# A seventh load buffer in place of the fourth split half piece, in an eight-core two-layer trunk

## The chip, the cores and the metric

The kernel runs on all 8 cores of one Trainium2 chip. The cores work on different tokens and exchange nothing. The metric is the device time of the slowest core in microseconds (us); lower is better.

## What is computed

Two pre-norm residual layers over 512 tokens of width 2048, all in float32. Layer 0 is stick-breaking attention with 16 heads of 128, layer 1 a gated short convolution of width 3. Both gate their branch with a SiLU path before the output projection.

```python
def rmsnorm(x, g): return x * lax.rsqrt(jnp.mean(x * x, axis=-1, keepdims=True) + EPS) * g

def stick_breaking_mixer(xn, w_in, w_out):
    q, k, v, gate = jnp.split(xn @ w_in, 4, axis=-1)
    ...                                    # scores, log_sigmoid, reverse cumsum, exp, weighted sum of v
    return (o * jax.nn.silu(gate)) @ w_out

def short_conv_mixer(xn, w_in, conv_w, conv_b, w_out):
    b_gate, c_gate, u, gate = jnp.split(xn @ w_in, 4, axis=-1)
    y = causal_conv3(c_gate * u, conv_w) + conv_b
    return (b_gate * y * jax.nn.silu(gate)) @ w_out

for i in range(2): x = x + mixer_i(rmsnorm(x, norm_g[i]), ...)
```

## The kernel before

Each core owns 64 of the 512 tokens (four blocks of 16, with 2 halo tokens before each, so 72 columns, `Q`). It needs every weight matrix in full, so it loads 160 tiles of 1 MB (128 partitions by 8 KB) from memory, in the order that `load_order` (L115) fixes, on one queue, SP's. The order is cut into these stages: queries (16 wide pieces), scores (16 `k` tiles), native gates (8 `g` tiles), the weighing loop (16 `v` tiles, mixed with the 8 pieces of the wide gates and with the first pieces of what follows), the output projection of layer 0 (16 pieces, `W_OUT0`), the input projections of layer 1 (8 stages of 4 wide pieces and 4 native tiles, `W_IN1`), and the output projection of layer 1 (16 pieces, `W_OUT1`).

**Load buffers.** `ring` holds `SLOTS` = 6 tiles. After the weighing loop has begun, `late_ring` (8 tiles, in the room of x, each free once the loop has passed two of its 16 steps) and two last tiles join it. A load goes to the slot that the order gives it. SP works the list strictly in order (L346 to L366): before each load it waits until the former tenant of that slot is used up (`wait_used`, L328). For a wide piece that is the DVE operation that has split its second half (`w_lo`), for `k`, `g`, `v` and native tiles the TensorE work that read it. While SP waits for one slot, no later load is issued, whatever slots are free.

**Split half pieces.** A wide piece is not multiplied as it lands. Each half (128 x 1024) is split into a high part by ACT (`w_high`, L388) and a low part by DVE (`low_part`, L300), in one of `SPLITS` = 4 pairs of buffers, `wh` and `wl`. ACT may write half n once TensorE has used half n - `SPLITS` (L393). TensorE waits for `w_lo` and uses a half in 6 matrix products (`wide`, L953) or, in layer 1 and in `W_OUT1`, in 4 (`wide_own`, L969).

**Where splits stand.** The order of each engine is written out by hand. In the weighing loop over `kt`, ACT runs `w_high(HALVES * W_GATE + SPLITS + kt)`, then two `u_scale`; DVE runs `w_low` of the same half, `u_scale`, `add_last`, and at `kt == 8` also `gate_copy(0)`, which needs TensorE's transposes after step 7. The first four gate halves are split in the score stage (at `kt` 14 and 15), so that the loop's last four splits are the first four halves of `W_OUT0`. TensorE runs `weighted_x(kt)` (L1104) and then `output_tiles(kt - 1)` (L1131), which waits for `v` tile kt - 1 and also multiplies gate half kt + 1.

In what follows v4 is `v` tile 4, ot(4) is `output_tiles(4)`, wx(4) is `weighted_x(4)`, and piece (4,3) is wide piece 3 of wide block 4. Blocks 4 and 5 are the wide gates, block 6 begins `W_OUT0`, block 10 `W_IN1`, block 18 `W_OUT1`.

Of the kernel before, what the change touches and what calls it, by code (L numbers as in the profile page):

```python
# [28 lines left out]
KT = D // P  # L29
# [13 lines left out]
GROUP = 4  # L43
# [18 lines left out]
HALVES = 2 * PIECES  # L62
PART = PIECE // 2
PART_KT = KT // HALVES
SLOTS = 6
LATE_SLOTS = HALVES
LAST_SLOTS = 2
LATE_KT = KT // LATE_SLOTS
SPLITS = 4
AHEAD = range(SPLITS)  # L70
BEHIND = range(SPLITS, HALVES)
WIDE_GATES = 2
NATIVE_GATES = GROUPS - WIDE_GATES
# [4 lines left out]
W_GATE = W_Q + GROUPS  # L78
W_OUT0 = W_GATE + WIDE_GATES
# [35 lines left out]
def load_order():  # L115

    def wide(w):
        return [("wide", w, piece) for piece in range(PIECES)]

    def natives(stage):  # L120
        return [("n", stage, i) for i in range(GROUP)]

    early = [what for w in range(W_Q, W_GATE) for what in wide(w)]
    gates = [what for w in range(W_GATE, W_OUT0) for what in wide(w)]
    for kt in range(KT):
        early += [("k", kt, 0)] + (gates[0:2] if kt == KT - 3 else [])
    early += [("g", i, 0) for i in range(GROUP * NATIVE_GATES)] + gates[2:4]

    late = [what for w in range(W_OUT0, W_IN1) for what in wide(w)]
    for stage in range(STAGES * (D // WIDE)):  # L130
        own, native = wide(W_IN1 + stage), natives(stage)
        late += own + native if stage == 0 else [what for pair in zip(own, native) for what in pair]
    late += [what for w in range(W_OUT1, W_END) for what in wide(w)]

    order = [(what, n % SLOTS) for n, what in enumerate(early)]
    first = len(order)
    taken = 0
    for kt in range(KT):
        if kt >= 2 and kt % 2 == 0 and kt // 2 + 3 < len(gates):
            order.append((gates[kt // 2 + 3], (first + taken) % SLOTS))  # L140
            taken += 1
        if kt >= 4 and kt % 2 == 0:
            order.append((late.pop(0), SLOTS + kt // 2 - 2))
        order.append((("v", kt, 0), (first + taken) % SLOTS))
        taken += 1
    ring = [(first + taken + n) % SLOTS for n in range(SLOTS)]
    cycle = [ring[0], ring[1], SLOTS + 6, ring[2], ring[3], SLOTS + 7, SLOTS + LATE_SLOTS, ring[4], ring[5],
             SLOTS + LATE_SLOTS + 1] + [SLOTS + n for n in range(6)]
    return order + [(what, cycle[n % len(cycle)]) for n, what in enumerate(late)]

# [7 lines left out]
def wait(engine, semaphore, value):  # L158

    if value > 0:  # L160
        engine.wait_ge(semaphore, value)
# [7 lines left out]
def trunk(nc, x_k, x_d, x_q, x_own, mask_in, params, w_wide, w_k, w_v, w_g, w_n, out):  # L169
    with ExitStack() as ctx:  # L170
        def sb(name, shape, dt=F32, at=ctx):
            return at.enter_context(nc.sbuf_tensor(name, shape, dt))
# [4 lines left out]
        ring = sb("ring", [P, SLOTS, PIECE])  # L177
        wh = sb("w_high", [P, SPLITS, PART], F32R)
        wl = sb("w_low", [P, SPLITS, PART], F32R)
        with ExitStack() as layer0:  # L180
# [115 lines left out]
        def wait_landed(engine, what):  # L296
            n = LOAD_OF[what]
            engine.wait_ge(landed[SLOT_OF[n]], 16 * (len(BEFORE[n]) + 1))

        def low_part(engine, n, w, i):  # L300
            return engine.tensor_tensor(wl[:, n % SPLITS, :], raw_part(w, i), wh[:, n % SPLITS, :].bitcast(F32), ALU.subtract)  # L301

        def raw_part(w, i):
            return slot(("wide", w, i // 2))[:, PART * (i % 2):PART * (i % 2 + 1)]
# [82 lines left out]
        def _(act):  # L387
            def w_high(n):  # L388

                w, i = divmod(n, HALVES)  # L390
                if i % 2 == 0:
                    wait_landed(act, ("wide", w, i // 2))
                wait(act, w_used, n - SPLITS + 1)  # L393
                nc.scalar.copy(wh[:, n % SPLITS, :], raw_part(w, i)).then_inc(w_hi, 1)  # L394
# [29 lines left out]
            def tokens_square(t):  # L424

                act.wait_ge(xd_landed[t], 16)
                nc.scalar.activation(x_split[:, :, 0, t, :], x_raw(t), ACT.Square, accum_out=ssq_t[:, t:t + 1]).then_inc(tokens_squared, 1)
# [62 lines left out]
            w_high(2)  # L490
            w_high(3)
            act.dma_start(mask[:, :], mask_in).then_inc(mask_landed, 16)
            for n in range(SPLITS, HALVES):
                w_high(n)
            root(0, Q, 1)
            for n in range(HALVES, HALVES * GROUPS):
# [6 lines left out]
            for kt in range(KT):  # L503
                if kt + 1 < KT:
                    qp_high(kt + 1, 0)
                    qp_high(kt + 1, 1)
                if kt + 2 < KT:
                    xk_high(kt + 2)
                if kt + 1 < KT:
                    qp_high(kt + 1, 2)  # L510
                if SQUARES_AT <= kt < SQUARES_AT + TB:
                    tokens_square(kt - SQUARES_AT)
                if kt == SQUARES_AT + TB:
                    root(1, P, TB)
                if HALVES_AT <= kt < HALVES_AT + TB:
                    tokens_high(kt - HALVES_AT)
                if kt >= KT - 2:
                    w_high(HALVES * W_GATE + 2 * (kt - KT + 2))
                    w_high(HALVES * W_GATE + 2 * (kt - KT + 2) + 1)
            softplus_abs(0)  # L520
            softplus_exp(0)
            softplus_abs(1)
# [10 lines left out]
            native_silu(1)  # L533
            for kt in range(KT):

                w_high(HALVES * W_GATE + SPLITS + kt)
                u_scale(kt, 0)
                u_scale(kt, 2)
                if kt == 7:
                    gate_silu(0)  # L540
                    act.dma_start(x1[0:Q, :], x_own).then_inc(own_landed, 16)
                if kt == KT - 1:
                    gate_silu(1)
# [30 lines left out]

            for w in range(W_OUT0, W_END):
                for i in range(HALVES):
                    if w > W_OUT0 or i >= SPLITS:
                        w_high(HALVES * w + i)
                    if W_OUT0 < w <= W_IN1 and i == 3:
                        x1_square(w - W_OUT0 - 1)  # L580
                    if W_OUT0 < w <= W_IN1 and i == (6 if w < W_IN1 else 4):
                        x1_high(w - W_OUT0 - 1)
                    if w == W_IN1 and i == 7:
                        root(2, Q, 1)
                    if W_IN1 < w <= W_OUT1:

                        j, stage = divmod(w - W_IN1 - 1, STAGES)
                        if i == 3:
                            move_low(STAGES * j + stage, w - 1, BANKS_OWN[stage])
                            if stage == C:  # L590
                                c_copy(j)
                        if stage == GATE and i == 6:
                            gate1_silu(j)

                        if stage == GATE and j > 0 and i == 1:
                            f_high(j - 1)
                        if w == W_OUT1 and i == 5:
                            f_high(j)
                    if w > W_OUT1 and i == 3:
                        m = w - W_OUT1 - 1  # L600
                        move_low(2 * D // WIDE + m, w - 1, BANKS_OUT1[m])
# [3 lines left out]
        def _(dve):  # L605
            def w_low(n):
                dve.wait_ge(w_hi, n + 1)
                low_part(nc.vector, n, *divmod(n, HALVES)).then_inc(w_lo, 1)
# [162 lines left out]
            for kt in range(KT):  # L771
                if kt + 1 < KT:
                    qp_low(kt + 1, 0)
                    qp_low(kt + 1, 1)
                if kt + 2 < KT:
                    xk_low(kt + 2)
                if kt + 1 < KT:
                    qp_low(kt + 1, 2)
                if kt == SQUARES_AT + TB:
                    dve.wait_ge(tokens_squared, TB)  # L780
                    inverse_rms(1, ssq_t[:, :], rs_t[:, :])
                if HALVES_AT <= kt < HALVES_AT + TB:
                    tokens_low(kt - HALVES_AT)
                if kt >= KT - 2:
                    w_low(HALVES * W_GATE + 2 * (kt - KT + 2))
                    w_low(HALVES * W_GATE + 2 * (kt - KT + 2) + 1)
            dve.wait_ge(mask_landed, 16)
            dve.wait_ge(scored, KT)
            for chunk in Z_CHUNKS[GROUPS:] + Z_CHUNKS[0:GROUPS]:
# [14 lines left out]
            gate_scale(1)  # L804
            for kt in range(KT):

                w_low(HALVES * W_GATE + SPLITS + kt)
                u_scale(kt, 1)
                add_last(kt)
                if kt == 8:  # L810
                    gate_copy(0)
# [88 lines left out]

            for w in range(W_OUT0, W_END):
                for i in range(HALVES):
                    if w > W_OUT0 or i >= SPLITS:
                        w_low(HALVES * w + i)
                    if W_OUT0 < w <= W_IN1:
                        m = w - W_OUT0 - 1
# [398 lines left out]
```

## Time and profile before

| | us |
|---|---|
| median of 3 runs (lowest, highest) | 645.69 (645.65, 734.97) |
| profiled execution, its own time | 649.27 |
| its span, slowest core | 647.6 |
| spans of the other cores | 644.2 to 646.9 |
| median of the cores of die 0, of die 1 | 646.4, 644.9 |

The profile shows the slowest core, core 0. "Busy" is the time in which an engine has an instruction running. A wait is put down to the engine that released it last. PE is TensorE, PEld its weight loads, DVE VectorE, ACT ScalarE, SPq the issuing of loads. The granted clock is 1.00 at the higher of TensorE's two levels and 0.50 at the lower one.

### The profile page before, as it was taken

The page shows a single profiled execution, that of the slowest core. Times are in us where ns is not written, and L with a number is a line of the kernel's source. Part 1 is how long each engine was busy: PE and PEld are TensorE (multiplying, and loading weights), DVE is VectorE, ACT ScalarE, POOL GpSimd, SP SyncE. Part 2 cuts the span into 40 slices and gives each one's busy share as a digit, 9 for nine tenths or more (in the row PEclk, how much of TensorE's full clock was granted, in tenths as well). Part 3 has the DMA queues.
Part 4 walks back from the last instruction along what each step waited for, and adds up shares of the span by engine and source line. Part 5 has one row for each costly group of instructions (what it writes and reads, how often), then busy time and mean ns, then how long its engine had stood idle before and what let it go on. Part 6 is the DMA issues. An engine that isn't in the chain of part 4 may idle for free.

```text
span 647.6 us, 10132 instructions; the slowest of 8 cores (644.2 to 647.6 us)
## 1 busy us (share of the span) xinstructions
PE 623.1 (96%) x4366; PEld 552.6 (85%) x4366; DVE 340.5 (53%) x446; ACT 294.8 (46%) x354; POOL 1.2 (0%) x9
## 2 busy tenths in 40 slices
PE   6999999999999999999999999999999999999785
PEld 5655999999999999998999965689999999998553
DVE  4787433355464242222322379973664654554996
ACT  4664325545438242222222277753444444244574
POOL 0000000000000000000000000000000000000000
PEclk8899999999999999999999999999999999999699
DMA  8999999776329851789979599999999999999993
GB/s 251 327 336 335 315 309 320 191 176 215 132 72 306 278 190 42 231 249 275 306 243 300 183 309 336 340 333 335 337 325 333 334 341 348 320 329 345 332 343 113
DMA packets 30591, 178.65 MB, mean 276 GB/s; under 512 B 3212, under 2 KB 7436, under 8 KB 9996
## 3 DMA queue, kind: packets, MB, share of 16 engines
q1 hardware_dynamic: 30176, 177.29, 84.7%
q10 hardware_dynamic: 372, 0.73, 0.4%
q8 instruction: 34, 0.56, 0.4%
q14 instruction: 9, 0.07, 0.0%
HBM read 177.48 MB, written 0.52 MB: 275 GB/s over the span
## 4 chain that ended last, share of the span: by engine, by line
PE 69%; DMA 19%; DVE 6%; ACT 3%; SPq 1%; issue 1%; ACTq 0%; DVEq 0%
PE ps L963 14%; DMA late_ring<-w_wide 11%; PE ps L1057 10%; PE ps L1162 10%; PE ps L1119 9%; DMA ring<-w_wide 9%; PE ps L1038 8%; PE ps L1138 8%; PE ps L976 6%; DVE w_low L301 4%; PE ps L1085 2%; PE ps L1073 1%; ACT w_high L394 1%; SPq L358 1%; ACT softplus_sb L441 0%
## 5 line engine op out<-in xcount | busy, mean ns | idle before, releaser
L301 DVE TENSOR_TENSOR w_low<-ring,w_high 128x1024 fp32r<-128x1024 f32 x94 | 112.4, 1219 | 79.7 <-ACT w_high L394 79.6
L394 ACT CAST w_high<-ring 128x1024 fp32r<-128x1024 f32 x94 | 95.5, 1046 | 88.0 <-PE ps L963 42.9
L301 DVE TENSOR_TENSOR w_low<-late_ring,w_high 128x1024 fp32r<-128x1024 f32 x66 | 78.5, 1220 | 50.1 <-ACT w_high L394 50.0
L394 ACT CAST w_high<-late_ring 128x1024 fp32r<-128x1024 f32 x66 | 66.9, 1046 | 65.6 <-PE ps L976 32.8
L1057 PE MATMUL ps<-qp,x_halves 128*128 128x288 f32 (+2 forms) x528 | 78.3, 297 | 0.0
L1138 PEld LDWEIGHTS ps<-u,ring 128*128 128x128 f32 x512 | 68.6, 191 | 3.0
L1057 PEld LDWEIGHTS ps<-qp,x_halves 128*128 128x128 f32 x528 | 69.1, 190 | 0.1
L1138 PE MATMUL ps<-u,ring 128*128 128x72 f32 x512 | 66.9, 266 | 0.0
L1119 PE MATMUL ps<-a,x_split 128*128 128x180 f32 (+5 forms) x432 | 63.3, 303 | 0.0
L665 DVE SCALAR_TENSOR_TENSOR qp<-ps,prm,qp 128x360 fp32r<-128x360 f32 (+1 forms) x48 | 29.6, 618 | 63.8 <-ACT qp L421 63.8
L1038 PE MATMUL ps<-q_scaled,ring 128*128 128x72 f32 x512 | 62.8, 271 | 0.1
L1038 PEld LDWEIGHTS ps<-q_scaled,ring 128*128 128x128 f32 x512 | 61.8, 192 | 0.4 <-issue 0.2
L1119 PEld LDWEIGHTS ps<-a,x_split 128*128 128x128 f32 x432 | 60.9, 190 | 1.3 <-ACT u L472 0.3
L421 ACT ACTIVATE qp<-ps,prm 128x360 fp32r<-128x360 f32 (+1 forms) x48 | 27.9, 582 | 71.3 <-PE ps L1038 71.3
L1162 PEld LDWEIGHTS ps<-x_gained,late_ring 128*128 128x128 f32 x480 | 55.7, 192 | 1.2
L1162 PE MATMUL ps<-x_gained,late_ring 128*128 128x72 f32 x480 | 55.2, 274 | 0.0
L976 PE MATMUL ps<-w_high,x_split 128*128 128x512 f32 x128 | 53.3, 416 | 0.7 <-DVE w_low L301 0.7
L976 PE MATMUL ps<-w_low,x_split 128*128 128x512 f32 x128 | 50.3, 393 | 0.0
L1162 PEld LDWEIGHTS ps<-x_gained,ring 128*128 128x128 f32 x416 | 48.2, 192 | 0.9
L963 PE MATMUL ps<-w_high,xq_high 128*72 128x512 f32 x96 | 40.6, 423 | 7.8 <-DVE w_low L301 6.7
L1162 PE MATMUL ps<-x_gained,ring 128*128 128x72 f32 x416 | 47.9, 274 | 0.0
L963 PE MATMUL ps<-w_high,xq_low 128*72 128x512 f32 x96 | 40.0, 417 | 0.0
(131 smaller groups left out, 720.6 us busy)
## 6 DMA issues: line engine op xcount, KB each, us to landing
ring<-w_wide SPq DMA_DIRECT2D x47, 1024.0 KB, 15.7
late_ring<-w_wide SPq DMA_DIRECT2D x33, 1024.0 KB, 23.0
ring<-w_k SPq DMA_DIRECT2D x16, 1024.0 KB, 14.3
ring<-w_v SPq DMA_DIRECT2D x16, 1024.0 KB, 13.6
late_ring<-w_n SPq DMA_DIRECT2D x15, 1024.0 KB, 24.5
ring<-w_n SPq DMA_DIRECT2D x13, 1024.0 KB, 23.3
ring<-w_g SPq DMA_DIRECT2D x8, 1024.0 KB, 10.1
last_a<-w_wide SPq DMA_DIRECT2D x6, 1024.0 KB, 28.3
```

The source lines that it names most:

```text
L301: return engine.tensor_tensor(wl[:, n % SPLITS, :], raw_part(w, i), wh[:, n % SPLITS, :].bitcast(F32), ALU.subtract)
L394: nc.scalar.copy(wh[:, n % SPLITS, :], raw_part(w, i)).then_inc(w_hi, 1)
L421: nc.scalar.activation(qp[:, kt % 2, 0, columns], ps[:, BANKS_QP[unit % 2], 0:width], ACT.Copy, scale=prm[:, G_AT + kt:G_AT + kt + 1]).the ...
L665: nc.vector.scalar_tensor_tensor(qp[:, kt % 2, 1, columns], ps[:, BANKS_QP[unit % 2], 0:width], prm[:, G_AT + kt:G_AT + kt + 1], qp[:, kt ...
L963: last = nc.tensor.matmul(ps[0:Q, bank, :], (xs_low if product == 1 else xs_high)[:, kt, :], (wl if product == 2 else wh)[:, n % SPLITS, c ...
L976: last = nc.tensor.matmul(ps[0:2 * OWN, bank, :], xs[:, kt, :], part[:, n % SPLITS, WIDE * k:WIDE * (k + 1)], start=kt == 0 and part is wh ...
L1038: last = nc.tensor.matmul(ps[:, BANKS_QP[unit % 2], Q * (h - h0):Q * (h - h0 + 1)], slot(("k", kt, 0))[:, P * h:P * (h + 1)], q_s[:, h, :] ...
L1057: last = nc.tensor.matmul(by_head(z_bank(t, h0, h1, bank, c0), h1 - h0), x, q[:, h0:h1, Q - SEEN[t]:Q], start=kt == 0 and product == 0 and ...
L1085: last = nc.tensor.matmul(ps[:, BANKS_NG[j], Q * (i % GROUP):Q * (i % GROUP + 1)], weights[:, kt, :], xq[:, kt, :], start=kt == 0, stop=kt ...
L1119: nc.tensor.matmul(to, xl if product == 1 else xh, by_head(a_[:, int(product == 2), z_columns(t, h0, h1)], h1 - h0), start=t == TB - 2 and ...
L1138: last = nc.tensor.matmul(ps[:, BANK_O + c, Q * (h - h0):Q * (h - h0 + 1)], slot(("v", kt, 0))[:, P * h:P * (h + 1)], u[:, kt % 2, Q * h:Q ...
L1162: last = nc.tensor.matmul(ps[:, BANKS_NATIVE[stage % STAGES], Q * i:Q * (i + 1)], weights[:, kt, :], x1g[:, kt, :], start=kt == 0, stop=kt ...
```

## The change

`SLOTS` becomes 7 and `SPLITS` 3. The 8 KB a partition that a pair of split buffers takes become the seventh slot of `ring`. A new constant `EARLY_SPLITS` = 2 says how many halves of a later block are split ahead (it was `SPLITS`, so 4): two gate halves in the score stage, and two halves of `W_OUT0` in the weighing loop. The second gate piece is therefore loaded after the `g` tiles rather than before `k` tile 14, and the cycle of late slots is 17 long instead of 16.

```diff
-SLOTS = 6
+SLOTS = 7
...
-SPLITS = 4
+SPLITS = 3
+EARLY_SPLITS = 2
...
-        early += [("k", kt, 0)] + (gates[0:2] if kt == KT - 3 else [])
-    early += [("g", i, 0) for i in range(GROUP * NATIVE_GATES)] + gates[2:4]
+        early += [("k", kt, 0)] + (gates[0:1] if kt == KT - 3 else [])
+    early += [("g", i, 0) for i in range(GROUP * NATIVE_GATES)] + gates[1:4]
...
-    cycle = [ring[0], ring[1], SLOTS + 6, ring[2], ring[3], SLOTS + 7, SLOTS + LATE_SLOTS, ring[4], ring[5],
+    cycle = [ring[0], ring[1], ring[2], SLOTS + 6, ring[3], ring[4], SLOTS + 7, SLOTS + LATE_SLOTS, ring[5], ring[6],
...
-                if kt >= KT - 2:
-                    w_high(HALVES * W_GATE + 2 * (kt - KT + 2))
-                    w_high(HALVES * W_GATE + 2 * (kt - KT + 2) + 1)
+                if kt == KT - 2:
+                    w_high(HALVES * W_GATE)
+                    w_high(HALVES * W_GATE + 1)
...
-                w_high(HALVES * W_GATE + SPLITS + kt)
+                w_high(HALVES * W_GATE + EARLY_SPLITS + kt)
...
-                    if w > W_OUT0 or i >= SPLITS:
+                    if w > W_OUT0 or i >= EARLY_SPLITS:
                         w_high(HALVES * w + i)
```

DVE's list of `w_low` changes in the same three places. By the order that the two lists give, the slot of v4 was last held by v0 and is now last held by gate piece (4,3); that of v6 by v2, now by (5,0); that of v8 by v4, now by (5,1).

## Rows read from the trace of the kernel before

**Rows 1.** The page, busy time of TensorE over the whole span:
```profile
PE 623.1 (96%) x4366; PEld 552.6 (85%) x4366; DVE 340.5 (53%) x446; ACT 294.8 (46%) x354; POOL 1.2 (0%) x9
```

**Rows 2.** Busy time by stretch: us, engines, granted clock, DMA share, GB/s:
```profile
224.00:368.00 144.00, 142.89 (x1095) 137.70 (x1094) 41.60 (x53) 41.48 (x57) 0.00 (x0) 1.00 0.70 219
372.00:592.00 220.00, 219.00 (x1476) 188.40 (x1475) 135.38 (x181) 109.60 (x128) 0.00 (x0) 1.00 1.00 333
604.00:612.00 8.00, 7.01 (x17) 4.78 (x16) 7.01 (x9) 5.25 (x6) 0.00 (x0) 0.50 1.00 342
```

**Rows 3.** Waits of SP: for whom, us in total, times, longest:
```profile
SPq L358 <- DVE w_low L301: 206.0, 47, 19.1
```

**Rows 4.** Timeline of SP, weighing loop: start, us, operation:
```profile
254.90 0.33 SPq L358 DMA_DIRECT2D ring<-w_wide  x1
...
255.75 2.15 SPq L358 DMA_DIRECT2D ring<-w_v  x2
272.63 0.33 SPq L358 DMA_DIRECT2D ring<-w_wide  x1
```

**Rows 5.** L358 in short windows: one load each, and its time to landing:
```profile
L358 SPq DMA_DIRECT2D ring<-w_wide x1: 328/328/328, 254.9 to 254.9; - x1
...
DMA to landing us min/median/max: 8.4/8.4/8.4
...
L358 SPq DMA_DIRECT2D ring<-w_wide x1: 328/328/328, 290.3 to 290.3; - x1
...
DMA to landing us min/median/max: 7.1/7.1/7.1
...
L358 SPq DMA_DIRECT2D ring<-w_v x1: 328/328/328, 327.4 to 327.4; - x1
...
DMA to landing us min/median/max: 5.9/5.9/5.9
```

**Rows 6.** Timeline of ACT, DVE and TensorE from wx(4) to ot(4):
```profile
265.62 1.07 ACT L472 ACTIVATE u<-ps,prm 128x432 f32<-128x432 f32 x2 [3.08 <-PE ps L990]
270.29 1.05 ACT L394 CAST w_high<-ring 128x1024 fp32r<-128x1024 f32 x1 [3.60 <-PE ps L963]
...
271.38 1.23 DVE L301 TENSOR_TENSOR w_low<-ring,w_high 128x1024 fp32r<-128x1024 f32 x1 [4.13 <-ACT w_high L394]
...
274.28 0.78 PE L1138 MATMUL ps<-u,ring 128*128 128x72 f32 x6
```

**Rows 7.** Timeline of DVE and TensorE between wx(8) and ot(8):
```profile
307.32 0.46 DVE L727 COPY gates_t<-ps 128x288 f32<-128x288 f32 x1 [3.31 <-PE ps L983]
...
311.35 0.78 PE L1138 MATMUL ps<-u,ring 128*128 128x72 f32 x6
```

**Rows 8.** Waits of TensorE from 224 to 592 us, the longest of them:
```profile
PE ps L963 <- ACT gate L478: 1.1, 1, 1.1
```

**Rows 9.** TensorE's first long wait (timeline), and its clock afterwards (by stretch):
```profile
11.38 0.42 PE L963 MATMUL ps<-w_high,xq_high 128*72 128x512 f32 x1 [4.05 <-DVE w_low L301]
...
12.00:13.00 1.00, 1.00 (x5) 0.54 0.98 336
...
15.00:16.00 1.00, 1.00 (x8) 0.75 0.92 270
```

**Rows 10.** Start of `W_OUT0`: the chain's piece, then ACT and DVE:
```profile
372.02 16.69 PE ps L963 x72
...
374.26 3.07 ACT L394 CAST w_high<-late_ring 128x1024 fp32r<-128x1024 f32 x3
...
375.34 4.63 DVE L301 TENSOR_TENSOR w_low<-late_ring,w_high 128x1024 fp32r<-128x1024 f32 x4 [0.42 <-ACT w_high L394]
```

**Rows 11.** Timeline of DVE at the step from `W_OUT0` to `W_IN1`:
```profile
417.85 0.69 DVE L821 TENSOR_TENSOR x<-ps,x 72x512 f32<-72x512 f32 x1 [0.48 <-PE ps L963]
```

**Rows 12.** `W_OUT1`: DVE's first and last of 26 splits, ACT's last wait:
```profile
606.89 5.82 DVE L301 TENSOR_TENSOR w_low<-late_ring,w_high 128x1024 fp32r<-128x1024 f32 x5 [0.52 <-ACT w_high L394]
...
639.39 2.34 DVE L301 TENSOR_TENSOR w_low<-last_u,w_high 128x1024 fp32r<-128x1024 f32 x2
...
638.05 2.00 ACT L394 CAST w_high<-last_u 128x1024 fp32r<-128x1024 f32 x2 [0.47 <-DMA last_u<-w_wide]
```

**Rows 13.** Timeline, end of the scores, and TensorE's wait after softplus:
```profile
186.33 4.63 DVE L301 TENSOR_TENSOR w_low<-ring,w_high 128x1024 fp32r<-128x1024 f32 x4 [0.35 <-ACT w_high L394]
...
209.18 0.74 PE L1073 MATMUL ps<-a,later 128*128 128x288 f32 x4 [0.79 <-DVE a L686]
```

More of the change, by code:

```diff
@@ L492, in _ @@
             act.dma_start(mask[:, :], mask_in).then_inc(mask_landed, 16)
-            for n in range(SPLITS, HALVES):
+            for n in range(4, HALVES):
                 w_high(n)
@@ L783, in _ @@
                     tokens_low(kt - HALVES_AT)
-                if kt >= KT - 2:
-                    w_low(HALVES * W_GATE + 2 * (kt - KT + 2))
-                    w_low(HALVES * W_GATE + 2 * (kt - KT + 2) + 1)
+                if kt == KT - 2:
+                    w_low(HALVES * W_GATE)
+                    w_low(HALVES * W_GATE + 1)
             dve.wait_ge(mask_landed, 16)
@@ L805, in _ @@
             for kt in range(KT):
-                w_low(HALVES * W_GATE + SPLITS + kt)
+                w_low(HALVES * W_GATE + EARLY_SPLITS + kt)
                 u_scale(kt, 1)
@@ L902, in _ @@
                 for i in range(HALVES):
-                    if w > W_OUT0 or i >= SPLITS:
+                    if w > W_OUT0 or i >= EARLY_SPLITS:
                         w_low(HALVES * w + i)
```

## The prediction, made before the changed kernel ran

> **What bounds the kernel now.** The page comes first: TensorE is busy 96% of the span, the other engines about half [rows 1]. The busy time by stretch says where that could hide another limit. In the weighing loop TensorE is full and the DMA engines are not (0.70, 219 GB/s); from 372 to 592 us both are full [rows 2]. At 333 GB/s one load of 1.049 MB takes 1.049 / 0.333 = 3.15 us. After 592 us TensorE thins out and DMA stays full, and the last wait of ACT is one for a load [rows 12]. So the chain of the end is DMA, up to there it is TensorE, and the two meet at about 592 us.
>
> The waits of SP show what holds loads back: 206 us of waiting for a DVE split, the longest 19.1 us [rows 3]. The timeline of SP shows its form in the weighing loop: nothing for 17.7 us, then a burst of four, released by the second split of a gate piece [rows 4]. TensorE's own waits there come to almost nothing [rows 8], since each `v` tile is issued long before its use: the burst after 255.75 us brings v4, which ot(4) reads at 274.28 [rows 4, 6].
>
> **The change, part by part.** The intended gain is one more load in flight. Where the end is bound by DMA it can be worth one load, 3.15 us, and no more. But the slot of v4, v6 and v8 now belongs to a gate piece before them, and the gate pieces are split later, because only two halves are ahead.
>
> *v4.* It waits for the second half of (4,3), which is now split at `kt` = 5 instead of 3. ACT takes it up after `u_scale(4)`: 265.62 + 1.07 = 266.69, `w_high` 1.05 to 267.75, `w_low` 1.23 to 269.0 [rows 6]. TensorE has by then used the half three before, so the third buffer costs nothing here. SP issues v4 at 269.05, 13.3 us later than before. The first load of a burst took 7.1 to 8.4 us to land, a load without others behind it 5.9 [rows 5]. v4 heads a burst of four; I take 7.7, the middle of the first two. It lands at 276.75, and ot(4) wants it at 274.3 [rows 6]: TensorE stalls 2.4 us (bounds 0.6 with 5.9, 3.1 with 8.4). Behind it stands all of TensorE's work; there is no other cover, as the loop runs without gaps.
>
> *v6.* The same by the pattern (two steps of 8.86 us later: 274.48 - 265.62), for (5,0) at `kt` = 7: 2.4 us. TensorE already waits 1.1 us in ot(6) for the first gate's SiLU [rows 8], and that wait is inside the new one. Net 1.2 (bounds 0 and 2.0).
>
> *v8.* It waits for the second half of (5,1), at `kt` = 9. On DVE this split stands behind `gate_copy(0)`, which ends at 307.32 + 0.46 = 307.8 [rows 7]. Then 1.23 for the split and 7.7 for the landing: 316.7, where ot(8) wants v8 at 311.35 [rows 7]. Stall 5.4 us (bounds 3.6 and 6.1). v5, v7 and v9 follow in the same bursts one load later and are wanted 8.9 us later; v10 and up have over 10 us in hand.
>
> *Clock.* After a wait of 4.05 us the clock stood at its lower level (1.2 GHz) from about 12.5 to 15.3 us [rows 9]. Lost work there: 0.46 + 0.5 + 0.5 + 0.25 = 1.7 us. The stall of v8 is longer. I take 1.3 (bounds 0 and 1.7; the 8 us and more at 0.50 after 604 us [rows 2] are a rival below).
>
> *Landing, by the skill.* The rows say 5.9 to 8.4 us per load [rows 5]. The Trainium skill, "DMA: Bandwidth & Descriptors", section "Anatomy of one DMA — SWDGE (gpsimd) path", fits 2.0 us plus bytes over 436 GB/s, which is 4.4 us for 1 MB; it is a fit for another issuing path, and the trace disagrees. By that estimate v4 and v6 would be in time, v8 2.1 us late, and the total 651.
>
> *Start of `W_OUT0`.* Four halves used to be ready, now two. TensorE takes 16.69 / 12 = 1.39 us a half [rows 10] and wants the third at 372.02 + 2.78 = 374.8. ACT can begin it at 374.26, DVE at 375.34, done about 376.5 [rows 10]. Stall 1.7.
>
> *Three buffers in `W_OUT0`.* From the end of one half to the start of the half three later: ACT 1.05, DVE 1.23, about 0.3 between them, 2.6 us, against two halves of TensorE, 2.78. It just holds. DVE's other work on x1 (0.69 at 417.85 [rows 11], and two shorter ones per block) meets only 0.2 us of slack, where four buffers had 1.6. I take 0.4 (bounds 0 and 2).
>
> *Step to `W_IN1`.* `x1_add(3)` stands behind the split of (10,0)'s second half. That half was ready before 417.85 [rows 11]; with three buffers it needs the last but one half of `W_OUT0` used, so it ends about 1.1 us later and the DVE chain there with it. TensorE is released by that chain: 1.1. In the rest of `W_IN1` natives of 3.5 us separate the pairs, so a third buffer suffices: 0.
>
> *`W_OUT1`.* DVE splits 26 halves and adds three outputs from 606.89 to 641.73 with 1.5 us of waits [rows 12], so DVE is nearly the bound. With three buffers the loop split, product (1.3 with its release), cast, split takes 3.65 us for three halves, 1.22 each against DVE's own 1.14: 26 x 0.08 = 2.1 us more, and about 1 more while the clock is low. Against it, the loads are no longer late: -1.5 us of waits, and the chain before 606.89 loses about 1.0 us of waiting for loads. Sum +0.3 (bounds -2.5 and +3).
>
> *Scores.* Two splits fewer stand before the masking; DVE's four end at 190.96, just after the last score. TensorE's wait of 0.79 [rows 13] may shrink: -0.3 (bounds -0.8 and 0).
>
> *The gain.* The loop ends 2.4 + 1.2 + 5.4 + 1.3 = 10.3 us later, and its slots come free later with it. One load more in flight takes 3.15 off for DMA, and the late split of (5,3), in whose slot v14 goes, gives back about 1.3 of that: the last load lands some 8.5 us later than before. DVE, 13 us late, asks for it after that. The extra load is hidden behind the TensorE and DVE chain: 0.
>
> **Sum:** 2.4 + 1.2 + 5.4 + 1.3 + 1.7 + 0.4 + 1.1 + 0.3 - 0.3 = 13.5 us. The profiled execution took 649.27 (span 647.6 and 1.7 around it), so it would take 662.8; it stands 3.6 above the median of the runs. On the median 645.69 that is 659.2, rounded to 659.
>
> **Rivals.**
>
> *Short landings.* With 5.9 us for all three, as the load at 327.4 took [rows 5], the stalls are 0.6, 0 and 3.6, and no clock falls: in sum 0.6 + 3.6 + 1.7 + 0.4 + 1.1 + 0.3 - 0.3 = 7.4, so 653. For it: a lone load did so. Against: each of the three heads a burst. The page's fit named above would push further this way.
>
> *The other side: one load ahead, nothing late.* If the `v` tiles are in time, because the splits run earlier than I place them, and TensorE reaches 592 us no later than now, then the DMA chain decides and ends 3.15 us sooner: 642.5. It decides as soon as all stalls together stay under about 1 us, since at 592 TensorE and DMA already meet. For it: DMA at 1.00 to the end [rows 2]. Against: the slots of v4, v6, v8.
>
> *No effect.* Fewer halves ahead hold one load buffer longer each, so what is buffered ahead stays 18 MB (16 + 2 before, 17 + 1 after), and nothing is late: 645.7.
>
> *A low clock that stays.* After the stalls the clock stays low as long as after 604 us, about 10 us [rows 2], costing 5 instead of 1.3 in the loop, and three buffers at 1.87 us a half cost 3 more in `W_OUT1`: 666.
>
> **Chances.** The sum 0.53, own range 655 to 663; short landings 0.16; one load ahead 0.12; no effect 0.07; low clock 0.12. The range 649 to 667 leaves out the two cases without stalls, 0.19. About 2%, 13 us, is what a measurement here can tell from no change; 2% over is 658.6. Of the sum's 0.53 some 0.33 lie above it, with the low clock 0.45 for slower; faster by 2% needs 632.8 or less, which no case reaches: 0.02; within 2% the rest, 0.53.
>
> **What would show it.** TensorE waiting for `ring<-w_v` three times, about 2, 2 and 5 us, at ot(4), ot(6), ot(8) (274, 294 and 316 us), the 1.1 us wait for the gate gone; v4 issued near 269 us; a wait of about 1.7 us for `w_low` two halves into `W_OUT0`; ACT in `W_OUT1` waiting for TensorE instead of DMA. The forecast is wrong if the `v` tiles land in time, or if the last `W_IN1` product ends at 595 us as now.

## The result, and the profile after

| | before | after |
|---|---|---|
| median, us | 645.67 | 666.9 |
| lowest, us | 645.43 | 664.86 |
| profiled execution, us | 649.27 | 666.85 |
| span of the slowest core (core 0 in both) | 647.6 | 665.1 |
| spans of the other cores | 644.2 to 646.9 | 653.6 to 662.4 |

The ratio after to before is 1.0324, 95% interval [1.0303, 1.0344]: slower, by 21 us. The forecast was 659.0 with a range of 649 to 667, so the time lies at the range's upper edge. The verdict is the one that I gave 0.45, not the one that I gave 0.53. Executions in which one die ran far longer at a lower clock (734.97 us for one of the kernel before, and the profiled one of kept_busy_v8 below) are left out of every ratio and of the table of stages.

The page's line on the engines, core 0, as in [rows 1]:

```profile
PE 633.6 (95%) x4366; PEld 558.9 (84%) x4366; DVE 342.8 (52%) x446; ACT 295.2 (44%) x354; POOL 1.2 (0%) x9
```

TensorE is busy 10.5 us longer, with the same 4366 products. The rows below show a product of one form at 0.43 us where the granted clock is 1.00 and at 0.68 us where it is 0.50, so the clock has part in this. The stretches beside those of [rows 2] (length, busy times, granted clock, DMA share, GB/s; the last three are finer):

```profile
224.00:368.00 144.00, 136.96 (x995) 130.99 (x994) 38.11 (x48) 35.83 (x52) 0.00 (x0) 0.95 0.58 194
384.00:604.00 220.00, 216.84 (x1440) 183.88 (x1438) 137.94 (x183) 112.38 (x130) 0.00 (x0) 0.99 1.00 339
...
276.00:282.00 6.00, 6.00 (x37) 5.58 (x37) 1.22 (x1) 0.07 (x1) 0.00 (x0) 0.72 0.96 283
...
318.00:328.00 10.00, 9.04 (x39) 8.46 (x40) 0.00 (x1) 0.00 (x0) 0.00 (x0) 0.50 0.80 305
...
390.00:394.00 4.00, 4.00 (x12) 2.26 (x12) 2.11 (x2) 1.67 (x2) 0.00 (x0) 0.62 0.99 340
```

The weighing loop has 7 us of TensorE idle and two stretches at a lower clock (276 to 282 us and 318 to 328 us); a third lies at the start of `W_OUT0` (390 to 394 us). The waits of TensorE from 240 to 640 us (for whom, us in total, times, longest) name the idle time; beside [rows 8], the wait for the gate's SiLU is gone:

```profile
PE ps L1139 <- DMA ring<-w_v: 7.0, 3, 4.3
PE ps L977 <- DVE w_low L302: 5.5, 8, 1.6
PE ps L964 <- DVE w_low L302: 1.9, 1, 1.9
```

The timeline of SP in the loop, beside [rows 4], and the landing time of v4 and v8, the first loads of their bursts, on core 0, then of v4 (the shorter of the two) on core 5:

```profile
268.50 1.08 SPq L359 DMA_DIRECT2D ring<-w_v  x2
...
289.50 0.80 SPq L359 DMA_DIRECT2D ring<-w_v  x2
...
312.13 0.81 SPq L359 DMA_DIRECT2D ring<-w_v  x2
```

```profile
L359 SPq DMA_DIRECT2D ring<-w_v x1: 327/327/327, 268.5 to 268.5; - x1
...
DMA to landing us min/median/max: 6.9/6.9/6.9
...
L359 SPq DMA_DIRECT2D ring<-w_v x1: 328/328/328, 312.1 to 312.1; - x1
...
DMA to landing us min/median/max: 6.8/6.8/6.8
...
L359 SPq DMA_DIRECT2D ring<-w_v x2: 327/328/328, 266.8 to 267.6; - x2
DMA to landing us min/median/max: 5.0/6.1/7.1
```

v4 is issued at 268.50 and TensorE takes it up at 268.5 + 6.9 = 275.4. The timeline of TensorE (start, us, operation, idle time before it and what ended it):

```profile
275.44 0.89 PE L1139 MATMUL ps<-u,ring 128*128 128x72 f32 x6 [1.42 <-DMA ring<-w_v]
276.13 0.43 PE L964 MATMUL ps<-w_high,xq_high 128*72 128x512 f32 x1
...
277.01 0.68 PE L964 MATMUL ps<-w_high,xq_low 128*72 128x512 f32 x1
...
280.92 0.43 PE L964 MATMUL ps<-w_high,xq_low 128*72 128x512 f32 x1
...
296.41 0.89 PE L1139 MATMUL ps<-u,ring 128*128 128x72 f32 x6 [1.37 <-DMA ring<-w_v]
...
318.96 1.55 PE L1139 MATMUL ps<-u,ring 128*128 128x72 f32 x6 [4.26 <-DMA ring<-w_v]
...
327.47 0.68 PE L964 MATMUL ps<-w_low,xq_high 128*72 128x512 f32 x1
...
388.76 0.42 PE L964 MATMUL ps<-w_high,y_high 128*72 128x512 f32 x1 [1.91 <-DVE w_low L302]
```

A gate product of 0.43 us shows the higher level of the clock (2.4 GHz), one of 0.68 us the lower (1.2 GHz). After the idle 1.42 us the products become slow 1.5 us later and stay so for some 4 us; after the next, 1.37 us, none does; after 4.26 us they are slow at once, up to 328 us. The last row is the third half of `W_OUT0`; behind it the clock falls once more (0.62 from 390 to 394 us).

Where the time went, stage by stage, from the starts of TensorE's first products of each stage and the ends of the last native product and of the last low split:

| us | loop | `W_OUT0` | `W_IN1` | `W_OUT1` |
|---|---|---|---|---|
| before, core 0 | 142.8 | 45.8 | 177.6 | 46.5 |
| after, core 0 | 155.2 | 50.0 | 178.4 | 47.0 |
| after, core 5 | 147.0 | 48.5 | 178.3 | 47.1 |

On core 0 that is +12.4, +4.2, +0.8 and +0.5, less 0.4 before the loop: 17.5 us, the difference of the spans. On cores 2 to 7, whose granted clock is 1.00 all through `W_OUT0`, that stage takes 48.4 or 48.5 us with the same wait of 1.9 us; the 1.5 us more of cores 0 and 1 are the clock. The loop is 70% of the 17.5 us, and of its 12.4 us only 1.42 + 1.37 + 4.26 - 1.1 (the gate's wait, absorbed) = 5.95 are idle time. The other 6.5 are products at the lower clock.

### The profile page after: what moved, and what is told of

It reads as the page before. It is cut to its first block, busy times and chain, and to the rows that moved or that the text cites. A ratio compares the mean times of both kernels' runs of the same rounds, so it can differ in the third digit from the quotient of the medians.

```text
span 665.1 us, 10132 instructions; the slowest of 8 cores (653.6 to 665.1 us)
## 1 busy us (share of the span) xinstructions
PE 633.6 (95%) x4366; PEld 558.9 (84%) x4366; DVE 342.8 (52%) x446; ACT 295.2 (44%) x354; POOL 1.2 (0%) x9
## 4 chain that ended last, share of the span: by engine, by line
PE 82%; DVE 8%; ACT 4%; DMA 4%; issue 1%; SPq 0%; DVEq 0%; ACTq 0%
PE ps L1163 17%; PE ps L964 16%; PE ps L977 11%; PE ps L1058 10%; PE ps L1039 8%; PE ps L1120 7%; PE ps L1139 7%; DVE w_low L302 5%; DMA ring<-w_v 3%; ACT w_high L395 2%; PE ps L1086 2%; DMA ring<-w_wide 1%; PE ps L1074 1%; PE ps L984 1%; ACT softplus_sb L442 0%
## 5 line engine op out<-in xcount | busy, mean ns | idle before, releaser
L302 DVE TENSOR_TENSOR w_low<-ring,w_high 128x1024 fp32r<-128x1024 f32 x100 | 121.1, 1222 | 50.7 <-ACT w_high L395 49.7
L395 ACT CAST w_high<-ring 128x1024 fp32r<-128x1024 f32 x100 | 103.9, 1048 | 56.8 <-PE ps L977 34.7
L302 DVE TENSOR_TENSOR w_low<-late_ring,w_high 128x1024 fp32r<-128x1024 f32 x62 | 74.7, 1220 | 38.7 <-ACT w_high L395 38.0
L395 ACT CAST w_high<-late_ring 128x1024 fp32r<-128x1024 f32 x62 | 64.0, 1048 | 61.7 <-PE ps L977 55.2
L1139 PEld LDWEIGHTS ps<-u,ring 128*128 128x128 f32 x512 | 73.7, 203 | 11.2 <-DMA ring<-w_v 7.7
L1139 PE MATMUL ps<-u,ring 128*128 128x72 f32 x512 | 71.6, 279 | 7.0 <-DMA ring<-w_v 7.0
L473 ACT ACTIVATE u<-ps,prm 128x432 f32<-128x432 f32 (+1 forms) x32 | 17.1, 586 | 114.8 <-PE ps L991 114.8
L1163 PEld LDWEIGHTS ps<-x_gained,late_ring 128*128 128x128 f32 x512 | 59.4, 192 | 1.2
L1163 PE MATMUL ps<-x_gained,late_ring 128*128 128x72 f32 x512 | 58.9, 274 | 0.0
L715 DVE TENSOR_SCALAR u<-ps,prm 128x360 f32<-128x360 f32 x16 | 9.5, 593 | 91.4 <-PE ps L991 91.4
L1163 PEld LDWEIGHTS ps<-x_gained,ring 128*128 128x128 f32 x416 | 48.4, 192 | 1.0
```

Source lines behind the costliest of these rows:

```text
L473: nc.scalar.activation(u[:, kt % 2, columns], ps[:, BANK_U + c, 0:width], ACT.Copy, scale=prm[:, G_AT + kt:G_AT + kt + 1]).then_inc(u_act, 1)
L1139: last = nc.tensor.matmul(ps[:, BANK_O + c, Q * (h - h0):Q * (h - h0 + 1)], slot(("v", kt, 0))[:, P * h:P * (h + 1)], u[:, kt % 2, Q * h:Q ...
L1163: last = nc.tensor.matmul(ps[:, BANKS_NATIVE[stage % STAGES], Q * i:Q * (i + 1)], weights[:, kt, :], x1g[:, kt, :], start=kt == 0, stop=kt ...
```

## The experiments

Theory 1: v4, v6 and v8 are late because of the slot they wait for, TensorE stands, and its clock falls behind each stall. Theory 2: three pairs of split buffers are the cost, wherever splits are used. A third question is what the seventh load buffer brings. The ratio of a run is to the kernel before on the same chip, whose medians there were 648.6 to 651.0. Stages are those of the slowest core of the profiled execution:

| | ratio, 95% interval | loop | `W_OUT0` | `W_IN1` | `W_OUT1` |
|---|---|---|---|---|---|
| changed_again | 1.0266 [1.0217, 1.0315] | 153.2 | 50.0 | 178.4 | 47.0 |
| slots_redealt | 1.0098 [1.0082, 1.0114] | 142.8 | 51.4 | 178.4 | 47.4 |
| three_ahead | 1.0080 [1.0064, 1.0096] | 143.0 | 49.1 | 178.4 | 46.8 |
| late_v | 1.0442 [1.0393, 1.0491] | 170.4 | 48.3 | 177.6 | 43.3 |
| late_v8 | 1.0128 [1.0110, 1.0145] | 152.5 | 45.8 | 177.6 | 46.0 |
| kept_busy | 1.0204 [1.0186, 1.0223] | 149.4 | 52.2 | 178.2 | 47.3 |
| kept_busy_v8 | 1.0213 [1.0182, 1.0243] | | | | |
| splits_only | 1.0797 [1.0777, 1.0818] | 187.1 | 50.1 | 178.4 | 46.9 |
| three_ahead_six | 1.0348 [1.0324, 1.0373] | 163.5 | 47.1 | 178.4 | 47.4 |
| six_in_time | 1.0069 [1.0054, 1.0084] | 143.0 | 49.8 | 178.3 | 47.1 |
| three_in_use | 1.0068 [1.0048, 1.0088] | 142.8 | 50.8 | 178.2 | 46.7 |
| out1_busy | 1.0018 [1.0006, 1.0031] | 142.8 | 45.8 | 177.6 | 47.8 |

**slots_redealt: the tenancy undone.** The splits stay as in the change.

```diff
+    behind = {("v", 4, 0): ("v", 0, 0), ("v", 5, 0): ("v", 1, 0), ("wide", 5, 2): ("wide", 4, 3), ("v", 6, 0): ("v", 2, 0),
+              ("v", 7, 0): ("v", 3, 0), ("wide", 5, 3): ("wide", 5, 0), ("v", 8, 0): ("v", 4, 0), ("v", 9, 0): ("v", 5, 0),
...
+        return dict(order)[behind[what]] if what in behind else (first + taken) % SLOTS
...
-        order.append((("v", kt, 0), (first + taken) % SLOTS))
+        order.append((("v", kt, 0), next_slot(("v", kt, 0))))
```

> The changed kernel with only the tenancy of the seven load buffers re-dealt in the weighing loop: v4, v6 and v8 take the buffers of v0, v2 and v4 (free once their product is done) instead of those of gate pieces (4,3), (5,0) and (5,1). Splits, their order and the three buffers of halves stay. Theory 1 (the v tiles come late because their buffer waits for a late gate split, and the lower clock follows those stalls): no TensorE wait for a v tile, no clock at 0.50 between 240 and 372 us, the 12 us by which kt 15 is late on core 0 vanish, the start of W_OUT0 and what follows stay: 654.5 us (651 to 657). Theory 2 (three buffers of halves couple TensorE, ACT and DVE too tightly everywhere): the time stays at 663 or more. If one more load in flight were also worth its 3 us, 651.

TensorE's waits from 240 to 640 us, core 0:

```profile
PE ps L985 <- DVE w_low L310: 7.2, 10, 1.6
PE ps L972 <- DVE w_low L310: 1.9, 1, 1.9
PE ps L972 <- ACT gate L487: 1.1, 1, 1.1
```

No wait for a `v` tile is left, the gate's wait is back, and the loop takes the 142.8 us of before. 655.13 us, where 654.5 was expected; but the kernel before took 648.8 on this chip and not 645.7, so by the ratio it is 1.0098 against an expected 1.0136. Against theory 2: about two thirds of the loss is gone with three buffers in place.

**three_ahead: the splits moved back.** A third gate half ahead brings every later split forward by one step.

```diff
-EARLY_SPLITS = 2
+EARLY_SPLITS = 3
             native_silu(1)
+            w_high(HALVES * W_GATE + 2)
             for kt in range(KT):
...
             gate_scale(1)
+            w_low(HALVES * W_GATE + 2)
             for kt in range(KT):
```

> The changed kernel with a third half of the first gate split before the weighing loop, so that every later split, and with it the release of each gate piece's buffer, comes one step of 8.9 us earlier; seven load buffers and three of halves as in the changed kernel. Theory 1: v4, v6, v8 in time, no lower clock, start of W_OUT0 nearly without wait (three halves ready); what is left of the 21 us is the step to W_IN1 and the tight ring in W_OUT0, some 2 to 3 us: 648 us (645 to 650). Theory 2 (a ring of three is the cost): 655 or more. If the seventh load buffer is worth one load where nothing is late: 643 to 645.

The loop is in time here too (143.0) and the start of `W_OUT0` waits 0.5 instead of 1.9 us. But the ratio, 1.0080, lies over the 0.999 to 1.007 that the 645 to 650 of theory 1 come to (654.12 us over 648.8 for the kernel before on this chip): what is lost after the loop had been put too low, and nothing of a gain by the seventh load buffer is to be seen. Theory 2's "655 or more" is a ratio of 1.014, and that is not reached either.

**late_v and late_v8: the delay alone, in the kernel before.** `LATE_V` is {4: 42, 6: 44, 8: 46} in the first, {8: 46} in the second; the wait stands ahead of the load.

```diff
+                if what[0] == "v" and what[1] in LATE_V:
+                    sp.wait_ge(w_lo, LATE_V[what[1]])
                 sp.dma_start(slot(what), source(what)).then_inc(landed[SLOT_OF[n]], 16)
```

> The kernel before with nothing changed but three waits of SyncE: the loads of v4, v6 and v8 go out only after the gate halves 41, 43 and 45 are split low, which is where the change puts them. Theory 1: stalls of about 1.4, 1.4 and 4.3 us less the 1.1 us wait for the gate, and the lower clock behind them: 656 to 659 us, of which 4 to 6 us are clock. Rival (the clock is not tied to these stalls): 651 to 653 and no clock at 0.50 in the loop. Theory 2 (the ring of three does it): under 648.

> The kernel before with one wait more on SyncE: v8 goes out only after gate half 45 is split low, at about 309 us, where the change puts it too. Theory 1: one stall of 2.3 us on the cores whose loads land in 4.4 us and about 4 us on the others, and up to 4.5 us of lower clock behind it: the loop 8 to 9 us longer on the slower cores, of which W_OUT1 gives back up to 3 us, because its loads are late by that much in the kernel before: ratio 1.008 to 1.012 (651 to 653.5 for 645.7). Without a clock cost: 1.003 or less. No stall: 1.000.

late_v, core 3: SP issues v4 at 271.93; then TensorE at v4, v6 and v8, and its clock behind the first:

```profile
271.93 1.22 SPq L361 DMA_DIRECT2D ring<-w_v  x2
```

```profile
278.91 1.56 PE L1141 MATMUL ps<-u,ring 128*128 128x72 f32 x6 [5.61 <-DMA ring<-w_v]
...
306.70 1.55 PE L1141 MATMUL ps<-u,ring 128*128 128x72 f32 x6 [5.08 <-DMA ring<-w_v]
...
332.53 1.56 PE L1141 MATMUL ps<-u,ring 128*128 128x72 f32 x6 [4.65 <-DMA ring<-w_v]
```

```profile
279.00:289.00 10.00, 10.00 (x44) 9.42 (x45) 0.00 (x0) 0.80 (x1) 0.00 (x0) 0.50 0.86 282
```

676.4 us against 656 to 659 expected, as a ratio 1.0442 against 1.016 to 1.021. The waits reproduced more than the change does: with four buffers the split of half 41 must wait until TensorE has used half 37, in ot(3), so v4 goes out some 3.5 us later than in the changed kernel (268.50) and the stalls are 5.61, 5.08 and 4.65 us. That turned the run into a test of dose: 15.3 - 1.1 = 14.2 us idle, the loop 27.6 us longer, so 13.4 us of lower clock. `W_OUT0`, with its four pairs, is also longer here, 48.3 instead of 45.8 us, and without a wait over 0.3 us: the granted clock stands at 0.81 in parts of it, on cores 0 to 3 alone. That is neither of the two levels, 1.00 and 0.50, and three_in_use below comes back to it:

```profile
404.00:411.00 7.00, 7.00 (x28) 4.29 (x27) 5.91 (x6) 4.75 (x5) 0.00 (x0) 0.81 1.00 308
```

late_v8 has one stall and a ratio of 1.0128, just over the expected 1.008 to 1.012. On its core 1 the stall is 4.87 us and the loop 10.8 longer, on core 0 2.92 and 6.4:

```profile
315.91 1.55 PE L1141 MATMUL ps<-u,ring 128*128 128x72 f32 x6 [4.87 <-DMA ring<-w_v]
```

```profile
316.00:327.00 11.00, 11.00 (x48) 10.42 (x49) 0.73 (x1) 1.05 (x1) 0.00 (x0) 0.50 0.99 296
```

**kept_busy: the stalls kept, the idle time filled.** `KEPT_BUSY` is {4: 6, 6: 6, 8: 19}, and in kept_busy_v8 {8: 19}.

```diff
+                for i in range(KEPT_BUSY.get(kt, 0)):
+                    nc.tensor.matmul(ps[:, BANK_O + 2, 384:512], ident[:, :], ident[:, :], start=False, stop=False, skip_group_check=True)
                 wait_landed(pe, ("v", kt, 0))
```

> The changed kernel with products on an unused corner of a PSUM bank put in front of the waits for v4, v6 and v8 (6, 6 and 19 products of 128x128, some 1.4, 1.4 and 4.2 us), so that TensorE does not stand idle while it waits; nobody reads them. If the lower clock after the stalls costs about 6 us in the loop as the windows of the changed kernel read: no clock at 0.50 between 270 and 330 us and 661 us (659 to 663), although work was added. If the clock was not the cause of that loss, or is tied to the time of day and not to the idle time: 667 to 671.

The added products in front of ot(4), ot(6) and ot(8), and the stretch in which the changed kernel ran at 0.50, both on core 0:

```profile
273.43 1.50 PE L1136 MATMUL ps<-ident 128*128 128x128 f32 x12
...
292.50 1.50 PE L1136 MATMUL ps<-ident 128*128 128x128 f32 x12
...
311.86 4.40 PE L1136 MATMUL ps<-ident 128*128 128x128 f32 x38
```

```profile
318.00:328.00 10.00, 10.00 (x80) 9.68 (x80) 1.91 (x3) 2.00 (x3) 0.00 (x0) 1.00 0.49 145
```

The `v` tiles still come late, TensorE does 31 useless products more (62 records), and the kernel is faster than the changed one: 1.0204 [1.0186, 1.0223] against 1.0324 [1.0303, 1.0344] and, in the second measurement, 1.0266 [1.0217, 1.0315], which it only touches at the edge; but kept_busy and changed_again ran on different chips, and neither beside the first measurement. Expected were 661 us, a ratio of 1.024 (1.021 to 1.027), so it came out just better. Firmer is the trace: the loop of core 0 takes 148.4 us, 5.6 over before and no more than the added products (1.50 + 1.50 + 4.40, less the gate's 1.1), and on none of the eight cores is a stretch of the loop at a lower clock. So the lower clock in the loop follows from the idle time. (The slowest core, core 2, has a `W_OUT0` of 52.2 us at a mean clock of 0.88, again with stretches at 0.81; the ratio holds that too.) One part of this edit alone:

> The changed kernel with 19 products of 128x128 (4.2 us) in front of the wait for v8 alone; the two short stalls at v4 and v6 stay. If the lower clock comes with the length of the idle time, most of it belongs to v8's stall of 4.3 us (10 us at 0.50 on core 0, about 4.4 us lost) and the ratio falls by 0.006 to 0.008 from that of the changed kernel, with what follows v4 (about 1.6 us) left. If the short stalls cost as much as the long one: it falls by 0.003 or less.

1.0213 [1.0182, 1.0243] against 1.0266 [1.0217, 1.0315] for the changed kernel on the same chip. The fall of 0.0053 lies between the 0.006 to 0.008 and the 0.003 or less of the two cases, and the intervals overlap, so how the clock's cost divides between the long stall and the short ones is left to the trace: on core 0, 4.5 us behind v8 (the loop is 8.8 us later over that step, 4.26 of it idle) and 1.9 behind v4.

**splits_only: the split side with six load buffers.**

```diff
-SLOTS = 7
+SLOTS = 6
```

and the cycle of late slots of before.

> The changed kernel with six load buffers: only the split side of the change is made. Gate pieces (5,1), (5,2) and (5,3) now take the buffers of (4,3), (5,0) and (5,1), and SyncE comes to v4, v6 and v8 only after them, so each v is one or two loads further back in its burst. Theory 1: stalls of 4 to 9 us for each of the three, about the same again in lower clock, loop 25 to 35 us longer than before: ratio 1.05 (1.04 to 1.07). If the ring of seven did the damage (through its other order of buffers): this one is faster than the changed kernel, ratio under 1.03.

Core 6, TensorE at v4, v6 and v8:

```profile
283.65 1.55 PE L1139 MATMUL ps<-u,ring 128*128 128x72 f32 x6 [9.20 <-DMA ring<-w_v]
...
319.04 1.55 PE L1139 MATMUL ps<-u,ring 128*128 128x72 f32 x6 [11.84 <-DMA ring<-w_v]
...
349.69 1.55 PE L1139 MATMUL ps<-u,ring 128*128 128x72 f32 x6 [7.36 <-DMA ring<-w_v]
```

8% slower: in the expected direction and beyond the expected 1.04 to 1.07. The seventh buffer is thus no harm in itself. It shifts the tenancy so that v4, not a gate piece, heads the burst.

**three_ahead_six and six_in_time: the seventh load buffer taken from three_ahead.** The second also re-orders the loads of the loop, so that no `v` waits for a gate split or stands behind one.

```diff
+    behind = {v[0]: early[-6], v[1]: early[-5], gates[4]: early[-4], v[2]: early[-3], v[3]: gates[2], v[4]: v[0], v[5]: v[1],
+              gates[5]: gates[3], v[6]: v[2], v[7]: v[3], gates[6]: gates[4], v[8]: v[4], v[9]: v[5], gates[7]: gates[5],
+              v[10]: v[6], v[11]: v[7], v[12]: gates[6], v[13]: v[8], v[14]: gates[7], v[15]: v[9]}
+    for what, former in behind.items():
...
+        order.append((what, dict(order)[former]))
```

> As three_ahead (three buffers of halves, a third half split before the weighing loop), but with six load buffers as before, so against three_ahead only the seventh load buffer is gone. If the seventh buffer is hidden behind the chain of TensorE and DVE, whose last stage W_OUT1 takes about 47 us with three buffers of halves whether or not loads are late: the same ratio as three_ahead, 1.008 (1.006 to 1.012), and W_OUT1 at 47 us. If one load in flight is worth its 3.15 us: ratio 1.013 and W_OUT1 at about 50 us, with waits for loads in it.

> Three buffers of halves, three halves split before the weighing loop, and six load buffers, but the loads of the loop are put in such an order and such buffers that no v tile waits for a gate split (v4 takes the buffer of v0, v5 that of v1, v6 that of v2, and so on, each v pair ahead of the gate piece that is asked for with it). Against three_ahead (ratio 1.008) only the seventh load buffer is missing, and nothing is late in either. Loop 143.0 us, W_OUT0 47 to 49, W_IN1 178.4 as there. If the seventh buffer is hidden behind the chain of W_OUT1 with three buffers of halves (46.8 us): W_OUT1 at 46.8 and ratio 1.008 to 1.009. If it is worth its 3 us: W_OUT1 at 48.5 to 50 us, waits for loads in it, ratio 1.012 to 1.014.

three_ahead_six, SP on core 2:

```profile
263.30 0.33 SPq L359 DMA_DIRECT2D ring<-w_wide  x1
263.67 0.43 SPq L359 DMA_DIRECT2D late_ring<-w_wide  x1
264.15 1.18 SPq L359 DMA_DIRECT2D ring<-w_v  x2
```

A clear miss: 1.0348 where 1.008 was expected. I had looked only at the last stage. With six slots the gate piece (5,1) takes the slot of (4,3) and v4 goes out third behind it, although it has its own slot free; TensorE stands 9.8 us in three waits. In-order issue makes a slot's release a matter for every load behind it. With the order mended, six_in_time costs 1.0069 [1.0054, 1.0084], three_ahead with seven buffers 1.0080 [1.0064, 1.0096]: where nothing is late the seventh buffer brings nothing that can be measured. What speaks for the reason are the waits of ACT in `W_OUT1`: before, core 0, then six_in_time, core 1:

```profile
ACT w_high L394 <- DMA late_ring<-w_wide: 2.1, 2, 1.3
ACT w_high L394 <- DMA last_a<-w_wide: 1.5, 1, 1.5
ACT w_high L394 <- DMA ring<-w_wide: 1.5, 2, 0.9
ACT w_high L394 <- DMA last_u<-w_wide: 0.5, 1, 0.5
```

```profile
ACT w_high L393 <- PE ps L977: 11.3, 12, 3.4
ACT sq L560 <- PE ps L977: 2.5, 1, 2.5
```

Even with six buffers no load is late any more once three split buffers set the pace. With four buffers and loads in time (late_v, cores 0, 2, 3 and 7, mean granted clock 0.96) the stage takes 43.3 us. With three it takes 45.3 at that clock (six_in_time, cores 0, 5 and 6) and 46.8 to 47.1 at 0.93 and 0.89. So three buffers cost 2.0 us here at the same clock, and the rest of the 3.7 (47.0 - 43.3) goes with a lower clock. The kernel before takes 46.5 on core 0, at 0.89 and with the 5.6 us of waits for loads above, and 43.9 on core 1, at 0.92 and with 1.8 us of such waits; how its 3.2 us over 43.3 divide between late loads and clock is not separated. The change takes the late loads away and puts the third buffer's cost in their place.

**three_in_use: three split buffers alone, in the kernel before.**

```diff
-                wait(act, w_used, n - SPLITS + 1)
+                wait(act, w_used, n - (3 if n >= HALVES * W_OUT0 + SPLITS else SPLITS) + 1)
```

> The kernel before, with six load buffers, four pairs of split buffers and its own order of loads and splits, but from the fifth half of W_OUT0 on ACT may only be three halves ahead of TensorE instead of four. Everything up to 372 us is as before, and nothing is late. If three buffers of halves cost by themselves what slots_redealt, three_ahead and six_in_time have in common: W_OUT0 47 to 49 us instead of 45.8, W_IN1 178.4 instead of 177.6, W_OUT1 46.8 to 48.5, ratio 1.005 to 1.009. If that loss came from the order of the loads or from the start with fewer halves ready: ratio 1.000 to 1.002 and the three stages as before.

Core 2, a stretch inside `W_OUT0`:

```profile
384.00:400.00 16.00, 15.89 (x64) 9.70 (x63) 13.39 (x15) 11.63 (x14) 0.00 (x0) 0.81 1.00 344
```

1.0068, the same as six_in_time and at one with theory 2 for this remainder. `W_OUT0` took 50.8 us, more than the 49 expected, and the trace shows how: TensorE is busy 15.89 of 16 us with hardly a wait, but its granted clock is 0.81. On core 4, where it is 0.86 in this stretch and 1.00 from 400 us on, the stage takes 47.6.

Three pairs alone do not bring this 0.81. In the same execution, core 2 has it at 51 to 60 us, some 320 us before the edit acts; late_v has it with four pairs (above); and three_ahead_six, with three pairs, has 1.00 through all of `W_OUT0` on all eight cores and takes 47.1 us:

```profile
51.00:60.00 9.00, 9.00 (x39) 5.66 (x38) 7.61 (x9) 5.61 (x7) 0.00 (x0) 0.81 1.01 333
```

```profile
392.00:408.00 16.00, 15.47 (x68) 9.03 (x66) 13.17 (x16) 11.24 (x14) 0.00 (x0) 1.00 0.99 331
```

The runs went to different chips, and it goes with them: it shows in slots_redealt, three_ahead, late_v and kept_busy (one chip), in changed_again and six_in_time (a second) and in three_in_use (a third), and nowhere in late_v8, splits_only, three_ahead_six and out1_busy (a fourth). It begins and ends within 1 us on the two cores of a pair 0-1, 2-3, 4-5, 6-7. The kernel before was not traced on the first three. On the chip of three_in_use its mean granted clock on cores 0 to 3, over nine executions, was 0.968 to 0.976 and that of three_in_use in the traced execution 0.971 to 0.977, so it may well have had such stretches too. What sets it off stays open, and so does whether the tight ring draws it out (52 us on core 2 here, at most 22 us in the other runs). Where the clock is 1.00, `W_OUT0` with three pairs and three halves ready takes 47.1 us instead of 45.8, 0.5 of it the wait at its start: the ring itself costs 0.8.

**out1_busy: the filling tried on the kernel before**, in search of a version faster than both.

```diff
+                    if m > 0 or i > 0:
+                        nc.tensor.matmul(ps[:, 7, 0:P], ident[:, :], ident[:, :], start=True, stop=True)
```

> The kernel before with one product of 128x128 into an unused bank ahead of each half of W_OUT1 (31 in all, about 0.22 us each, read by nobody), in place of idle time of TensorE. If the lower clock of TensorE costs there as it does after the stalls of the weighing loop: the clock stays up after 604 us and the time falls by 1 to 2 us (ratio 0.997 to 0.999). If DMA and DVE alone set the end, no change (0.999 to 1.001); if the added products are in the way of the real ones, up to 3 us more (1.004).

```profile
604.00:612.00 8.00, 5.92 (x21) 4.63 (x21) 7.00 (x10) 5.25 (x6) 0.00 (x0) 0.79 1.00 341
```

The clock from 604 to 612 us rises from 0.50 [rows 2] to 0.79, and the time does not fall: 1.0018. That fits loads and DVE setting that stage. No version of this study beats the kernel before.

> The changed kernel as it is, beside kept_busy_v8 on one chip, to have the ratio to the kernel before on that chip: 1.030 to 1.035. Loop about 155 us on the cores whose loads take 6 us and 145 to 149 on the others.

1.0266 [1.0217, 1.0315] is below the expected 1.030 to 1.035, with a wider interval than the first time: on each execution other cores fall to the lower clock at other places. The loop takes 150.7 to 154.7 us on cores 1, 2, 3, 5 and 6 and 148.4 to 148.6 on the others.

## Why the forecast was right and where it was wrong

- **The chain of causes** held. v4 was issued at 268.50 (forecast 269.05), the three waits are at ot(4), ot(6) and ot(8), the gate's wait is gone, the step to `W_OUT0` waits 1.91 (forecast 1.7), and ACT in `W_OUT1` waits for TensorE instead of DMA.
- **The stalls** were over-sized by about 1 us each: 1.42, 0.27 net, 4.26 against 2.4, 1.2, 5.4; 5.95 in sum instead of 9.0. The term was the landing: 6.9 us instead of the 7.7 taken from loads that headed bursts [rows 5]. The fit of the Trainium skill (DMA: Bandwidth & Descriptors, Anatomy of one DMA — SWDGE (gpsimd) path) makes 4.4; the trace does not agree, the shortest landing of a `v` tile that heads its burst is 4.8 (v6 on core 1, issued at 285.8 us). That is also below the 5.9 that I took for the shortest possible.
- **The clock** is the step that failed: the term "1.3 (bounds 0 and 1.7)" of the sum. I took 1.3 us for all of it, from the lost work after the 4.05 us wait [rows 9]. There the lower clock was over after some 3 us. In the loop the stall of v8 cost 4.5 us, the loop in all 6.5, and the start of `W_OUT0` 1.5 more: 8.0 us instead of 1.3. The error of +6.7 and that of -3.05 on the stalls partly cancel. The rival "a low clock that stays", which had 0.12, had the mechanism in the loop (10 us at 0.50, as in [rows 2]) and the time, 666. The time is partly luck: 3 of its us were to come in `W_OUT1`, where +0.5 came, and it had no clock cost in `W_OUT0`.
- **Three buffers in `W_OUT0`**: 4.2 in all on core 0, of which 1.9 is the start, 1.5 the clock behind that wait (48.5 us where the clock stays up) and 0.8 the ring (forecast 0.4; three_ahead_six gives the same 0.8).
- **Step to `W_IN1`**: +0.8 against 1.1. **Scores**: -0.4 against -0.3. **`W_OUT1`**: +0.5 against +0.3, and the parts much as argued: three buffers cost 2.0 at the same clock (forecast 2.1) and more where it is lower, and the waits for loads are gone.
- **The extra load**: 0, as forecast, shown by six_in_time against three_ahead.
- **The sum** on core 0: -0.4 + 5.95 + 6.5 + 4.2 + 0.8 + 0.5 = 17.5 instead of 13.5. The medians differ by 21, since the profiled execution of the kernel before was 3.6 us over its median and that of the changed one was not. The metric takes the slowest of eight cores, and I followed one. On core 5 the `v` tiles land in time twice and its span is 653.6; the rival of short landings, 653, comes near that core, though its clock did fall behind the 2.30 us at v8, but the slowest one counts.
- **Short landings**, true of half the cores, fell for the other half; **one load ahead** fell with the late tiles, and six_in_time shows that the three buffers would take its gain even without them.

## What to carry to other kernels

A stall of TensorE in a stage that it fills costs more than its length: here the loop mostly grew by about twice the idle time (5.95 to 12.4, 14.2 to 27.6, 4.87 to 10.8), since products behind it ran at half speed. How much it is varies: on cores 7, 2, 5 and 1 of one execution 2.3 us of idle time at v8 made the loop 2.6, 4.2, 4.2 and 5.8 us longer. When a buffer moves from one ring to another, list for each load who had its slot and when that tenant is released, and what stands before it in an in-order queue; both changed here though no load was touched. Depth taken from the ring that feeds the bounding engine was paid at once (0.7%, of which the 0.81 clock may hold a part), depth given to the ring of loads was worth nothing.

## What was not expected of the hardware

- Loads issued alike do not land alike. The first load of the burst at 268 us took 4.9 to 5.0 us on cores 1, 2, 5 and 7 and 6.4 to 6.9 on cores 0, 3, 4 and 6, one of each pair 0-1, 2-3, 4-5, 6-7. In changed_again, the same kernel, the slower ones of the pairs were 1, 2, 5 and 6 (6.4 to 6.9 us against 5.0, on core 3 5.9). The Trainium skill (HBM Reference, Specifications (TRN2)) says that the two cores of a pair share one memory domain. That each pair has one of each kind agrees with this; no run here separates the cores of a pair.
- An idle time of 1.42 us was followed by about 4 us at the lower clock on core 0, one of 1.37 us by none, and on core 7 2.3 us cost next to nothing (the loop 2.6 us longer).
- Besides 1.00 and 0.50 the granted clock stood at 0.81 for stretches of 4 to 52 us with TensorE busy nearly throughout, on three of the chips, and never on a fourth. In this state the starts of products of 128x512 in three_in_use lie 0.26 us apart (386.10, 386.36, 386.63), where they lie 0.23 apart at 1.00 (before, 228.34, 228.57, 228.80).
